# Sample states as the moving operand in four 32-row blocks, and sample attention on each sequence's own keys

### Which function is being tuned?

```python
# SSD: eight sequences, each with a state of its own, 8 heads of 64 per group, state size 128
y_diag = jnp.einsum('bclsgr,bcsgrp->bclgrp', m, xc)
y_off = jnp.einsum('bclgn,bcgrpn,bclgr->bclgrp', cc, s_in, jnp.exp(a_cum))
y = (y_diag + y_off).reshape(b, nc * Q, H, P)[:, :L]

# attention: each sequence has 128 cached keys and 4 new ones; 4 query heads share a key head
s = jnp.einsum('bntkgd,bnskd->bnkgts', qb, kb.astype(qb.dtype)).astype(jnp.float32) * (HEAD_DIM ** -0.5)
s = jnp.where(mask[None, :, None, None], s, -jnp.inf)
pr = jax.nn.softmax(jnp.concatenate([s, sink], axis=-1), axis=-1)[..., :-1]
o = jnp.einsum('bnkgts,bnskd->bntkgd', pr.astype(q.dtype), vb.astype(q.dtype))
```

### What was edited?

The state product is turned round. For each of 8 sequences, `sample_y` multiplies a zero padded 128x32 piece of C (only the sequence's own 4 columns are filled) as weights with its whole state, 512 columns. Four sequences write to four blocks of 32 rows, and the other four add to the same blocks. ScalarE copies the result to `YN`, and each pair of heads then picks its rows with one product with `SEL4`. The states are loaded in four contiguous pieces at tiles 10 to 13; before, it was 15 to 18 and a piece had 128 columns of every sequence.

Sample scores are taken per sequence: 16 rows (token by head) of each sequence against its own 128 keys, two sequences to a 32-row block through zero padding, then against the 32 new keys. Mask add, maximum, exponential, transposes and copies have 160 columns. The masks are loaded in ten pieces, the sinks in an issue of their own.

```diff
-                            sp.dma_start(MSK, masks).then_inc(msk_in, 16)
+                            sp.dma_start(MSK[:, 0:3 * P], masks[:, 0:3 * P]).then_inc(msk_in, 16)
+                            new = masks[0:NSM, NMASK - NSM:NMASK].unsqueeze(1).to_broadcast([NSM, 4, NSM])
+                            sp.dma_start(MSK[:, 4 * P:4 * P + NSM], new).then_inc(msk_in, 16)
+                            own = masks[0:NS, 3 * P:4 * P].unsqueeze(1).to_broadcast([NS, 4, P])
+                            for b in range(NB):
+                                sp.dma_start(MSK[16 * b:16 * b + 16, 3 * P:4 * P], own).then_inc(msk_in, 16)
...
-                        if 15 <= k < 19:
+                        if 10 <= k < 14:
...
-                                sp.wait_ge(att_done, it(L, g))
-                            sp.dma_start(S0T.rearrange("p (b n) -> p b n", b=NB)[:, :, i * P:(i + 1) * P],
-                                         s0_t[L, g].rearrange("p (b n) -> p b n", b=NB)[:, :, i * P:(i + 1) * P]).then_inc(st_in[i], 16)
+                                sp.wait_ge(state_stored, L * (G * 16) + g * 16 + 16)
+                            c0, c1 = 2 * i * GW, 2 * (i + 1) * GW
+                            sp.dma_start(S0T[:, c0:c1], s0_t[L, g][:, c0:c1]).then_inc(st_in[i], 16)
...
-                        for b in range(NB):
-                            last = mm(YO.t[:, P + NS * b:P + NS * b + NS], S0T[:, b * GW + i * P:b * GW + (i + 1) * P],
-                                      cc[:, NPR + NS * b:NPR + NS * b + NS], start=True, stop=True)
+                        mm(YO.t[:, P:P + NSM], YN[:, i * P:(i + 1) * P], SEL4[:, :], start=True, stop=True).then_inc(YO.full, 1)
+
+                    def sample_y():
+                        use(YO, 1)
+                        wait(cz_ready, it(L, g))
+                        for half in range(2):
+                            for i in (2 * half, 2 * half + 1):
+                                wait(st_in[i], L * (G * 16) + g * 16 + 16)
+                            for q in range(4):
+                                b = 4 * half + q
+                                last = mm(YO.t[NSM * q:NSM * q + NSM, :], CZ[:, NSM * b:NSM * b + NSM], S0T[:, b * GW:(b + 1) * GW],
+                                          start=(half == 0), stop=(half == 1))
                         last.then_inc(YO.full, 1)
...
-                            for s, bk, n in ((0, YB, 0), (1, YO, 0), (2, A0, 1)):
-                                use(bk, n)
-                                keys = KC[0:64, s * 512:s * 512 + 512] if s < 2 else KCUR[0:64, NPR:T]
-                                w = 512 if s < 2 else NSM
-                                mm(bk.t[:, 0:w], QSM[0:64, :], keys, start=True, stop=True).then_inc(bk.full, 1)
+                            use(A0, 1)
+                            for new in range(2):
+                                for odd in range(2):
+                                    for q in range(4):
+                                        b, r = 2 * q + odd, NSM * q
+                                        c = NSM * b - 16 * odd
+                                        out = A0.t[r:r + NSM, P:P + NSM] if new else A0.t[r:r + NSM, 0:P]
+                                        keys = KCUR[0:64, NPR:T] if new else KC[0:64, b * P:(b + 1) * P]
+                                        last = mm(out, QZ[0:64, c:c + NSM], keys, start=(odd == 0), stop=(odd == 1))
+                            last.then_inc(A0.full, 1)
```

More of the change, by code:

```diff
@@ L149, in hybrid_step @@
         SEL = sb("select", HG, F32R)
+        SKS = sb("sample_sinks", 1)
+        SEL4 = sb("select_token", NSM)
         DEC = sb("decay_last", HG * 9)[:, :].rearrange("p (h n) -> p h n", n=9)
@@ L171, in hybrid_step @@
         SG2 = cut(T)
+        CZ = SBB
+        YN = G2.rearrange("p t n -> p (t n)")[:, 0:GW]
         USC = FB[0][:, 1:1 + SW_IN]
@@ L191, in hybrid_step @@
         QS = cut(2 * T).rearrange("p (t n) -> p t n", n=T)
-        QSM = cut(4 * NSM)
+        QZ = cut(NB * NSM + 4 * NS)
         KCUR = cut(T)
         KC = cut(NB * P)
+        MSK = cut(3 * P + P + NSM)
+        PT = WK[:, at[0] - (4 * P + NB * P + NSM):at[0] - NSM].rearrange("p (j n) -> p j n", j=4)
         VC = cut(NB * HD).rearrange("p (b d) -> p b d", d=HD)
         VCUR = cut(3 * HD).rearrange("p (c d) -> p c d", d=HD)
-        MSK = cut(NMASK)
         MX = cut(16)
@@ L202, in hybrid_step @@
         PR = cut(4 * 3 * P).rearrange("p (j n) -> p j n", j=4)
-        PS = cut(NB * P + NSM)
-        PT = cut(4 * 3 * P).rearrange("p (j n) -> p j n", j=4)
-        PTS = cut(9 * P)
+        PS = cut(P + NSM)
+        PTS = QS.rearrange("p t n -> p (t n)")[:, 0:2 * P]
+        assert at[0] <= LATE
         XSQ = cut(KT * T, 0)
@@ L257, in hybrid_step @@
         A0, A1 = Bank("a0", 0, 10, 3), Bank("a1", 0, 9, 3)
-        YB, YO = Bank("yb", 1, 7, 3), Bank("yo", 1, 7, 2)
+        YB, YO = Bank("yb", 1, 5, 3), Bank("yo", 1, 6, 2)
         T0, T1 = Bank("t0", 2, 8, 1), Bank("t1", 1, 8, 2)
@@ L297, in hybrid_step @@
             sem(n) for n in ("decay_ready", "mh_ready", "s0_ready", "y_used", "y_gated", "y_sq"))
-        sq_ready = sem("sq_ready")
+        sq_ready, cz_ready, yn_ready = sem("sq_ready"), sem("cz_ready"), sem("yn_ready")
         s1_ready, smp_state, s1_stored, state_stored, ssd_done = (
@@ L417, in _ @@
                             sp.dma_start(GP[:, :], gpar[L, g]).then_inc(gp_in, 16)
+                            sinks = gpar[L, g][0:1, G_SK:G_SK + 4].to_broadcast([NSM, 4])
+                            sp.dma_start(SKS[:, :], sinks).then_inc(gp_in, 16)
                             sp.dma_start(CSI[:, :], cs_in[L, g]).then_inc(sin_in, 16)
                             sp.dma_start(SCI[:, :], sc_in[L, g]).then_inc(sin_in, 16)
-                        if 15 <= k < 19:
-                            i = k - 15
+                        if 10 <= k < 14:
+                            i = k - 10
                             if i == 0:
-                                sp.wait_ge(att_done, it(L, g))
-                            sp.dma_start(S0T.rearrange("p (b n) -> p b n", b=NB)[:, :, i * P:(i + 1) * P],
-                                         s0_t[L, g].rearrange("p (b n) -> p b n", b=NB)[:, :, i * P:(i + 1) * P]).then_inc(st_in[i], 16)
+                                sp.wait_ge(state_stored, L * (G * 16) + g * 16 + 16)
+                            c0, c1 = 2 * i * GW, 2 * (i + 1) * GW
+                            sp.dma_start(S0T[:, c0:c1], s0_t[L, g][:, c0:c1]).then_inc(st_in[i], 16)
                 for k in range(4):
@@ L572, in y_pair @@
                     def y_pair(i):
-                        use(YB, 3 + i)
+                        use(YB, 1 + i)
                         wait(mh_ready, it(L, g, HG, 2 * i + 1))
@@ L582, in y_pair @@
                         last.then_inc(YB.full, 1)
-                        use(YO, 3 + i)
-                        cc = XC[:, 1, :]
-                        mm(YO.t[:, 0:P], S0[:, i * P:(i + 1) * P], cc[:, P:2 * P], start=True, stop=True)
-                        for b in range(NB):
-                            last = mm(YO.t[:, P + NS * b:P + NS * b + NS], S0T[:, b * GW + i * P:b * GW + (i + 1) * P],
-                                      cc[:, NPR + NS * b:NPR + NS * b + NS], start=True, stop=True)
+                        use(YO, 2 + i)
+                        mm(YO.t[:, 0:P], S0[:, i * P:(i + 1) * P], XC[:, 1, P:2 * P], start=True, stop=True)
+                        mm(YO.t[:, P:P + NSM], YN[:, i * P:(i + 1) * P], SEL4[:, :], start=True, stop=True).then_inc(YO.full, 1)
[9 more added lines that the diff above has]
+                                          start=(half == 0), stop=(half == 1))
                         last.then_inc(YO.full, 1)
@@ L618, in _ @@
                                 turn_probs(j)
-                        if k == 8:
+                        if k == 9:
                             wait(smp_prob, it(L, g))
[L621 to L628, removed]
+                            use(T0, 2)
+                            tr(T0.t[:, 0:P], PS[:, 0:P], ID)
+                            tr(T0.t[0:NSM, P:2 * P], PS[:, P:P + NSM], ID).then_inc(T0.full, 1)
                             wait(pt_ready, it(L, g, 4, 3))
@@ L636, in _ @@
                             o = A1.t[0:64, 0:P]
-                            mm(o, VCUR[0:NSM, 2, :], PTS[0:NSM, NB * P:9 * P], start=True, stop=False, skip_group_check=True)
+                            mm(o, VCUR[0:NSM, 2, :], PTS[0:NSM, P:2 * P], start=True, stop=False, skip_group_check=True)
                             for b in range(NB):
-                                mine = PTS[:, b * P:b * P + P].rearrange("p (j n) -> p j n", j=4)[:, :, NS * b:NS * b + NS]
-                                last = mm(o.rearrange("p (j n) -> p j n", j=4)[:, :, NS * b:NS * b + NS], VC[:, b, :], mine,
+                                last = mm(o[:, 16 * b:16 * b + 16], VC[:, b, :], PTS[:, 16 * b:16 * b + 16],
```

(48 more changed lines are left out.)

### Where does the old version spend its time?

The page is one execution under the profiler, slowest core; times in us unless marked ns, Lnnn a source line. Parts: engine busy times, 40 slices in busy tenths (PEclk is TensorE's granted clock), DMA queues, the critical chain, the costliest instruction groups (busy, mean ns, idle before and its releaser), DMA issues.

```text
span 2204.7 us, 39574 instructions
## 1 busy us (share of the span) xinstructions
PE 2108.5 (96%) x15750; PEld 2044.0 (93%) x15750; DVE 1404.4 (64%) x2329; ACT 1088.7 (49%) x2151; POOL 53.7 (2%) x141
## 2 busy tenths in 40 slices
PE   4899999999999999999968999999999999999999
PEld 3899999999999989999968999999999998999999
DVE  5476677577677674347564667676776776644575
ACT  4456456446455454345444564563564464533543
POOL 0000000001001000000000000000000000000000
PEclk9999999999999999999989999999999999999999
DMA  5645455455455355554536455454554553555544
GB/s 199 189 138 174 159 182 174 152 180 176 135 204 166 127 198 182 179 175 153 170 121 194 144 164 184 157 174 159 182 174 158 183 178 116 200 179 179 170 154 148
DMA packets 146369, 370.94 MB, mean 168 GB/s; under 512 B 28584, under 2 KB 65256, under 8 KB 144744
## 3 DMA queue, kind: packets, MB, share of 16 engines
q1 hardware_dynamic: 133552, 336.39, 46.3%
q10 hardware_dynamic: 12488, 29.65, 3.9%
q0 software_dynamic: 144, 2.36, 0.3%
HBM read 340.41 MB, written 32.01 MB: 169 GB/s over the span
## 4 chain that ended last, share of the span: by engine, by line
PE 80%; DVE 7%; DMA 5%; ACT 3%; DVEq 2%; SPq 1%; issue 1%; ACTq 1%
PE main L461 24%; PE main L463 23%; PE main L462 23%; DMA raw<-wts 4%; PE yo L587 2%; DVE wlo L1168 1%; PE yb L580 1%; DVE conv_sum L1402 1%; DMA ssm_p<-work 1%; PE yo L585 1%; DVEq L1200 1%; PE t L664 1%; ACTq L804 1%; DVEq L1290 1%; DVEq L1579 1%
## 5 line engine op out<-in xcount | busy, mean ns | idle before, releaser
L461 PE MATMUL main<-h_hi,whi 128*128 128x288 f32 x3952 | 1193.6, 302 | 55.4 <-DVE work L1198 18.6
L462 PE MATMUL main<-h_lo,whi 128*128 128x288 f32 x3952 | 1175.0, 297 | 0.0
L463 PE MATMUL main<-h_hi,wlo 128*128 128x288 f32 x3952 | 1170.8, 296 | 0.0
L1168 DVE TENSOR_TENSOR wlo<-raw,whi 128x1024 fp32r<-128x1024 f32 x568 | 691.8, 1222 | 451.6 <-ACT whi L786 438.7
L461 PEld LDWEIGHTS main<-h_hi,whi 128*128 128x128 f32 x3952 | 749.9, 190 | 77.0 <-issue 28.8
L786 ACT ACTIVATE whi<-raw 128x1024 fp32r<-128x1024 f32 x568 | 577.5, 1053 | 379.9 <-DMA raw<-wts 214.2
L462 PEld LDWEIGHTS main<-h_lo,whi 128*128 128x128 f32 x3952 | 751.5, 190 | 4.2 <-issue 2.7
L463 PEld LDWEIGHTS main<-h_hi,wlo 128*128 128x128 f32 x3952 | 752.8, 190 | 0.0
L1402 DVE SCALAR_TENSOR_TENSOR conv_sum<-conv_in,gpar_sb,conv_sum 128x312 f32<-128x312 f32 x144 | 90.2, 626 | 119.3 <-ACT conv_sum L948 111.3
L462 PE MATMUL main<-yssd_lo,whi 128*128 128x288 f32 x512 | 151.1, 295 | 0.0
L463 PE MATMUL main<-yssd_hi,wlo 128*128 128x288 f32 x512 | 150.9, 295 | 0.0
(11 more groups left out here) (271 smaller groups left out, 1819.1 us busy)
## 6 DMA issues: line engine op xcount, KB each, us to landing
raw<-wts SPq DMA_DIRECT2D x568, 512.0 KB, 3.6
work<-s_t SPq DMA_DIRECT2D x32, 512.0 KB, 6.0
ssm_s<-work ACTq DMA_DIRECT2D x8, 2048.0 KB, 8.0
work<-masks SPq DMA_DIRECT2D x8, 720.0 KB, 4.8
y_or_x<-xs SPq DMA_DIRECT2D x16, 288.0 KB, 4.3
xs<-y_or_x ACTq DMA_DIRECT2D x2, 2016.0 KB, 7.5
y_or_x<-x SPq DMA_DIRECT2D x4, 576.0 KB, 5.5
xs<-y_or_x POOLq DMA_DIRECT2D x1, 2304.0 KB, 7.6
```

Of the source, the lines that this page charges most:

```text
L461: mm(out, w_hi, x_hi_, start=start, stop=False)
L462: mm(out, w_hi, x_lo_, start=False, stop=False)
L463: return mm(out, w_lo, x_hi_, start=False, stop=stop)
L1168: return tt(dst, raw, hi.bitcast(F32), ALU.subtract)
```

### How long did it take before?

| | before |
|---|---|
| median of 3 runs | 2210.95 us |
| profiled execution | 2206.55 us, its span 2204.7 us |
| TensorE matmul busy | 2108.5 us, 96% |
| VectorE busy | 1404.4 us, 64% |
| ScalarE busy | 1088.7 us, 49% |
| mean granted clock | 0.985 |
| bytes moved by DMA | 370.94 MB, mean 168 GB/s |

### What was predicted before the run?

TensorE, busy 96% of the span, was taken as the bound: a middle gain of 37 us less 12 us for the mask issues gives 25 us, so 2186 us, 8 times in 10 between 2164 and 2212 us.

### What happened to the run time?

Faster: a run takes 1.3% less time than it did.

The changed kernel takes 2182.01 us (2181.59 to 2182.49, four runs), against 2211.07 us before in the same comparison (four runs): a ratio of 0.9869, interval 0.9852 to 0.9886, so 29 us or 1.3% faster.

A forecast was written before the change was run, and what follows sets the result against it.

The forecast's parts named there:

- TensorE is the bound: Whole kernel: TensorE is busy 96% of the span and the chain runs through it, so its queue's work counts.
- the old products cost their weights and not their 4 columns: Old state products, four times eight a pass: 1.68 us per call, 6.7 us a pass removed.
- Four blocks of rows: New state products of 512 columns: 1.8 us if all four blocks run together, 3.5 us if only two do.
- The gain on TensorE: TensorE's queue: 9.5 us a pass removed, 3.8 to 6.0 us added, so 28 to 46 us gained in all.
- the sixteen small score products: Sample scores in the new form: 1.0 to 1.5 us a pass.
- the other terms as forecast: Per pass: removed score products about 1.9 us, eight transposes two times 0.44 us; added transposes 0.2 us.
- The price of the mask issues: Ten mask issues on the chain before the next weights: 1.5 us a pass given back, 12 us in all.
- The delay itself: SyncE's queue before the next weights: ten issues instead of one of 0.59 us, some 4 to 5 us more.
- what of this reaches TensorE: Part of the issue delay, less a faster landing than 5.64 us, that TensorE loses: 1.5 us a pass.
- The wait was expected: Behind the late weights wait ScalarE, VectorE, then the scores, for which TensorE already waits 14.5 us in 8 passes.
- The worst case: Blocks run one after another and issues cost their full 4 us a pass: 2250 us; slower given 0.13.
- Off the path: Earlier load of the states and lighter softmax: off the path, no gain counted.

### Why was the prediction right, and where its terms were off?

The kernel became 29 us faster (2211.07 to 2182.01 us) for two opposite reasons. TensorE, which bounds it, has less to do: the products with the sample states as weights and 4 columns moving are replaced by products of 512 columns that run in four 32-row blocks at once. With the masks in a single issue, so without the new waits, the kernel took 2145.93 us, 65 us less than before. And nine more mask issues of SyncE, put ahead of weight loads that the chain waits for, take 36 us of that back. The prediction had both effects and the right sign of the sum. It put each of them far too low, and that these two errors cancel is luck.

- **TensorE is the bound, and the old products cost their weights and not their 4 columns.** Right. The four calls of 1.68 us in each of 8 passes went, and with the old state products put back alone the kernel took 2238.23 us, 56 us more. That is above the 35 us by which the durations of the products differ. 12 us of it are weight products at half clock, by the count of steps of 0.24 us instead of 0.133 us, and 5 us a float32 product of 512 columns that ran at half clock in five of the eight passes.
- **Four blocks of rows might work all together (1.8 us a pass) or two by two (3.5 us).** The prediction left this open and took the middle. They work all together: 1.85 us for eight products of 512 columns. With all eight added up in one block they took 6.98 us, 3.8 times as much, and the kernel 2235.60 us. Their order did not matter: with the two products of a block one behind the other it was 1.87 us and 2184.44 us. The Trainium skill, TensorEngine Tiling (Array Packing), section Theoretical Speedup, gives up to four times for a dimension of 32 or less; the traces agree, with 3.8.
- **The gain on TensorE was put too low**: 37 us forecast, 28 to 46 us its range. With the masks in one issue TensorE was busy 2047.0 us, 61.5 us less than before. In the changed kernel it was 45.7 us less: 15.8 us came back with the new waits, 11 us of it matmuls at half clock behind them. Eight products took 1.85 us where the middle between two and four blocks at once was taken, the sixteen small score products 0.69 us where 1.0 to 1.5 us were expected, and a pick 0.14 us where it was 0.2 us. With these and the other terms as forecast the sum is 9.5 less 3.3 us a pass, 50 us in all. The sum had nothing for the clock behind the old products: in the kernel before some 85 steps of 0.24 us stand behind products of 4 columns with no wait ahead of them, which is 9 us, and a float32 product of 512 columns took about 2.0 us instead of 1.1 us in three of eight passes, 3 us. The changed kernel has neither.
- **The price of the mask issues was put too low, by three times.** The mechanism was as foretold up to VectorE: the issues delay the weights, and behind those ScalarE and VectorE. The delay itself was forecast at 4 to 5 us; from the first of SyncE's issues behind the wait for the stored state to the weights it was 8.56 us instead of 3.17 us, 5.39 us more. The step that was mis-sized is what of this reaches TensorE: 1.5 us a pass was taken, 12 us in all, without a working, and 36 us were measured. At one of the borders the weights landed in 3.93 us instead of 5.64 us, so they were 3.68 us later, and TensorE's idle time grew by 3.26 us, nearly all of it. Over the six borders between groups it went from 10.4 us to 31.9 us, and each of these longer waits was followed by matmuls at half clock, for which the sum had nothing.
- **The wait was expected at the wrong place.** The prediction looked for it ahead of the scores, where TensorE waited 14.5 us before. 11.5 us of these stand in the first group of each layer (5.32 and 6.16 us), are no part of the six borders, and stayed at 11.3 us. The new waits are earlier in TensorE's queue: ahead of a product that needs the group norm (13.2 us in six times, no such wait before) and ahead of the weight products behind the rotation of the queries (28.6 us instead of 18.6 us).
- **That the issues and their place are the cause is shown by three runs.** With one issue it was 36 us less. The kernel before with its mask load cut into ten took 2241.29 us, 29 us more. The changed kernel with nine of the ten issues moved three tiles on took 2148.03 us, 2 us from the kernel with one issue, whose runs spread over 11 us; so they cost nothing that shows where nothing on the chain waits behind them. The Trainium skill, DMA: Bandwidth & Descriptors, section Rules for kernel authors, says to coalesce many small transfers into one large. The runs agree where the chain waits behind them (ten issues took 6.6 us of SyncE's queue, one took 0.59 us), and show no cost at the later place.
- **The errors are of opposite sign**, and only by that luck did the forecast of 2186 us come within 4 us of the time. The sum that the runs support is 2211 us less 65 us for TensorE's work plus 36 us for the mask issues, where the prediction had less 37 plus 12. With the gain as measured and the issues at the forecast price the time would be 2158 us, below the range of 2164 to 2212 us.
- **The worst case was added up wrongly.** Four blocks one after another and issues at 4 us a pass were said to give 2250 us. By the prediction's own terms TensorE would then gain 0.1 to 0.6 us a pass and lose 4 us, which gives about 2240 us. With all eight products in one block and the ten issues in place the kernel took 2235.60 us.
- **Off the path, as said:** the softmax on 160 columns and the contiguous state loads. VectorE's busy time fell by 16.6 us and the state loads landed in 5.3 us instead of 6.0 us. No run took these two away, so that they bring nothing is read from the chain and not shown.

How much of the 65 us by which the kernel with one mask issue is faster than the kernel before is the state products and how much the sample attention was not measured for each alone in a kernel without the mask waits; with those waits in place the state products were worth 56 us.

### What carries over to other kernels?

When a product has few moving columns and a wide stationary side, turn it round and spread it over the four 32-row blocks of one PSUM bank: eight float32 products of 512 columns then cost 1.85 us and not 6.98 us, in either order. Before small loads are added to a queue that also issues the weights, look at what the next issue in that queue is waited for by: nine issues of 0.6 us in each of 8 passes cost 36 us at one place, and nothing that shows three tiles on.

### What did the hardware show that was not expected?

- The granted clock fell to 0.50 behind the products of 4 columns although TensorE had been busy without a break: with the old state products put back, 1.85 us of them ended at 413.66 us and the clock was 0.50 from 414.30 to 417.40 us, while TensorE had been busy for 8.00 of the 8.00 us from 405 to 413 us. That these products bring it about is read from where the stretches stand. Such a stretch is also in the kernel before (0.55 over 3.80 us). With the states moving in 512 columns no such stretch stands between the groups, only behind waits.
- A wait of TensorE costs more than itself: in the changed kernel one of 3.27 us at a border, with another of 2.02 us 3.8 us ahead of it, was followed by 5.20 us at 0.50, in which 22 matmuls started 0.24 us apart and not 0.133 us, 2.3 us more.
- A float32 product of 32 columns that contracts over 32 rows took 0.33 us, over 128 rows 0.14 us. Why it is slower was not looked into.
